# Even layer of a two-block transformer kernel: another order for transposes, compression steps and the start of the output projection

**Trace summary.** One profiled execution on the slowest core, in us unless ns is written; L12 is line 12 of the kernel. 1 busy time (PEld: TensorE's weight loads), 2 busy tenths in 40 slices (PEclk: granted clock), 3 DMA queues, 4 the chain that ended last, 5 costly groups with the idle time before them and its releaser, 6 DMA issues.

```text
span 2456.9 us, 45173 instructions
## 1 busy us (share of the span) xinstructions
PE 2359.7 (96%) x15676; PEld 2112.0 (86%) x15676; DVE 1742.9 (71%) x3162; ACT 1350.2 (55%) x2520; POOL 42.0 (2%) x86
## 2 busy tenths in 40 slices
PE   8999999999999999899999999999999989998988
PEld 7889998999988888899999899988888867776866
DVE  4656998999755555675999899856556667765464
ACT  4545555777554545445444677645555536744533
POOL 1000000000000000000000000000000000000010
PEclk9999999999999999999999999999999999999999
DMA  6344555444566666455556444566665642344533
GB/s 227 121 143 151 179 171 163 147 139 144 170 193 195 190 194 191 145 179 173 179 170 174 144 143 143 170 194 190 212 187 176 190 122 83 95 159 138 159 110 120
DMA packets 136825, 397.45 MB, mean 162 GB/s; under 512 B 12304, under 2 KB 13520, under 8 KB 135920
## 3 DMA queue, kind: packets, MB, share of 16 engines
q1 hardware_dynamic: 134144, 384.97, 51.9%
q0 software_dynamic: 2544, 10.67, 1.3%
HBM read 394.54 MB, written 1.05 MB: 161 GB/s over the span
## 4 chain that ended last, share of the span: by engine, by line
PE 69%; DVE 24%; issue 4%; ACT 2%; POOL 0%; DMA 0%; DVEq 0%; ACTq 0%; POOLq 0%; SPq 0%
PE bank L968 28%; PE bank L952 14%; PE bank L838 11%; DVE wl L1582 8%; PE bank L844 7%; PE bank L981 4%; DVE arena L1786 1%; DVE arena L1787 1%; DVE arena L1789 1%; DVE arena L1788 1%; PE bank L905 1%; PE bank L893 1%; ACT wh L1233 1%; PE bank L878 1%; DVE arena L1785 1%
## 5 line engine op out<-in xcount | busy, mean ns | idle before, releaser
L1582 DVE TENSOR_TENSOR wl<-raw,wh 128x1024 fp32r<-128x1024 f32 (+1 forms) x732 | 893.8, 1222 | 516.1 <-ACT wh L1233 502.3
L1233 ACT ACTIVATE wh<-raw 128x1024 fp32r<-128x1024 f32 (+1 forms) x732 | 771.7, 1055 | 643.5 <-PE bank L968 340.1
L952 PE MATMUL bank<-xh,wh 128*128 128x256 f32 x2048 | 512.4, 288 | 0.0
L952 PE MATMUL bank<-xl,wh 128*128 128x256 f32 x2048 | 501.7, 283 | 0.0
L952 PEld LDWEIGHTS bank<-xh,wh 128*128 128x128 f32 x2048 | 392.0, 191 | 1.3 <-issue 0.2
L952 PEld LDWEIGHTS bank<-xl,wh 128*128 128x128 f32 x2048 | 392.8, 192 | 0.0
L952 PE MATMUL bank<-xh,wl 128*128 128x256 f32 x2048 | 293.2, 286 | 13.3 <-DVE wl L1582 13.3
L952 PEld LDWEIGHTS bank<-xh,wl 128*128 128x128 f32 x2048 | 262.8, 191 | 20.8 <-DVE wl L1582 19.2
L968 PE MATMUL bank<-wh,gl 128*128 128x512 f32 x1024 | 274.4, 390 | 1.7 <-DVE gl L1908 1.7
L968 PE MATMUL bank<-wh,gh 128*128 128x512 f32 x1024 | 274.1, 389 | 0.5 <-ACT gh L1391 0.5
L968 PE MATMUL bank<-wl,gh 128*128 128x512 f32 x1024 | 273.8, 389 | 0.0
(11 more groups left out here) (279 smaller groups left out, 2737.5 us busy)
## 6 DMA issues: line engine op xcount, KB each, us to landing
raw<-in_w_upT SPq DMA_DIRECT2D x256, 512.0 KB, 3.6
raw<-in_w_down SPq DMA_DIRECT2D x256, 512.0 KB, 4.3
raw<-in_l_w_in SPq DMA_DIRECT2D x84, 512.0 KB, 3.6
raw<-in_peer_w_query SPq DMA_DIRECT2D x32, 512.0 KB, 3.8
raw<-in_l_w_out SPq DMA_DIRECT2D x28, 512.0 KB, 3.7
raw<-in_attn_w_qkv SPq DMA_DIRECT2D x24, 512.0 KB, 4.3
raw<-in_conv_w_in SPq DMA_DIRECT2D x24, 512.0 KB, 3.8
arena<-in_na_bias POOLq DMA_DIRECT2D x4, 1024.0 KB, 5.9
```

What stands on the lines that cost most here:

```text
L952: last = pe.matmul(banks[b][:, 0:SEQ], lhsT=w[part][:, k, :], rhs=x_in[xp][:, k, :], start=(k == 0 and part == 0 and xp == 0), stop=(k == ...
L1233: act.activation(wh[:, n % SPLIT, 0:kts * cols], raw[:, n % RAW, 0:kts * cols], ACT.Copy)\
L1582: tt(wl[:, n % SPLIT, 0:kts * cols], raw[:, n % RAW, 0:kts * cols], wh[:, n % SPLIT, 0:kts * cols].bitcast(F32), ALU.subtract).then_inc(lo ...
```

**Starting point.**

| | before |
|---|---|
| median of 3 runs | 2457.4 us |
| profiled execution, its own time | 2458.76 us |
| its span in the profile | 2456.9 us |
| mean granted TensorE clock | 0.987 |
| TensorE busy | 2359.7 us (96%) |
| VectorE busy | 1742.9 us (71%) |
| ScalarE busy | 1350.2 us (55%) |
| DMA, mean | 162 GB/s |

**Computes.**

```python
def even_layer(x, mem_n, cos, sin, ...):
    h = rms_norm_2(x, norm_g)
    (nq, nkc, nvc, nks, nvs, nkw, nvw, ng, nz, mq, mk, mv, mz, eq, ez) = _split(h @ w_in, EVEN_SPLITS)
    kc = nsa_compress(rot(nkc), pe_k, w1_k, w2_k)      # blocks of 32 rows -> silu(. @ w1) @ w2
    vc = nsa_compress(heads(nvc), pe_v, w1_v, w2_v)
    gates = jax.nn.sigmoid(ng + gate_b).reshape(Bsz, T, NSA_BRANCHES, NSA_HEADS)
    # compressed, selected and window branch, 8 heads each, summed with the gates
    a_out = nsa_attention(rot(nq), kc, vc, rot(nks), heads(nvs), rot(nkw), heads(nvw), gates)
    b_out = moba_attention(rot(mq), rot(mk), heads(mv))       # 8 heads
    m_out = memory_attention(heads(eq), mem_n, w_mem_kv)      # 4 heads
    y = jnp.concatenate([a_out * jax.nn.silu(nz), b_out * jax.nn.silu(mz),
                         m_out * jax.nn.silu(ez)], axis=-1) @ w_out
    return x + y
```

**Change tried.** The plan of the even layer is another, the S steps of the first heads lie elsewhere, and the last three groups of gated rows are transposed between units of the output projection (`even_yT` is the body of the old `yT` branch). The order of the banks follows the plan.

```diff
@@ -177,18 +177,21 @@
 EVEN_COLS = ((EVEN["nkc"], 512), (EVEN["nq"], 512), (EVEN["nkw"], EVEN["nz"] - EVEN["nkw"]), (EVEN["mq"], 512),
              (EVEN["mk"], 512), (EVEN["mv"], 512), (EVEN["eq"], 512), (EVEN["nz"], 512), (EVEN["mz"], 512))
 EVEN_PLAN = {
-    (0, 3): [("vc", 0), ("rope", 0), ("rope", 1)], (1, 0): [("even_T", 0), ("cmp_blocks", 0), ("rope", 2)],
-    (1, 1): [("even_T", 1), ("cmp_blocks", 1), ("rope", 3)], (1, 2): [("hid", 0), ("even_T", 2)], (1, 3): [("hid", 1), ("rope", 4)],
-    (2, 0): [("hid", 2), ("rope", 5)], (2, 1): [("hid", 3)], (2, 2): [("cmp_hidden", 0), ("even_T", 3), ("even_T", 4)],
-    (2, 3): [("kvc", 0), ("kvc", 1), ("rope", 6), ("gates", 0)], (3, 0): [("cmp_S", 0), ("cmp_S", 1), ("rope", 7), ("cmp_max", 0)],
-    (3, 1): [("cmp_softmax", 0)], (3, 2): [("even_T", 5), ("cmp_T", 0)], (3, 3): [("cmp_O", 0), ("cmp_O", 1), ("rope", 8)],
-    (4, 0): [("rope", 9)], (4, 2): [("even_T", 6), ("even_T", 7)], (4, 3): [("rope", 10)], (5, 0): [("rope", 11)],
-    (5, 2): [("even_T", 8), ("even_T", 9)], (6, 3): [("silu", 2)], (7, 0): [("even_T", 10)], (7, 3): [("silu", 0)],
-    (8, 0): [("nsa_y", 0)], (8, 1): [("yT", 0), ("yT", 1)], (8, 2): [("y_low", 0), ("y_low", 1)], (8, 3): [("silu", 1)],
-    (9, 0): [("mem_y", 0), ("moba_y", 0), ("yT", 2), ("y_low", 2), ("yT", 3), ("y_low", 3), ("yT", 4), ("y_low", 4)],
+    (0, 3): [("vc", 0), ("rope", 0), ("rope", 1)], (1, 0): [("rope", 2)], (1, 1): [("even_T", 0), ("cmp_blocks", 0)],
+    (1, 2): [("even_T", 1), ("cmp_blocks", 1)], (1, 3): [("hid", 0), ("rope", 3), ("rope", 4)],
+    (2, 0): [("hid", 1), ("rope", 5)], (2, 1): [("hid", 2), ("even_T", 2)], (2, 2): [("hid", 3), ("even_T", 3), ("even_T", 4)],
+    (2, 3): [("cmp_hidden", 0), ("rope", 6), ("gates", 0)], (3, 0): [("kvc", 0), ("kvc", 1), ("rope", 7)],
+    (3, 1): [("cmp_S", 0), ("cmp_S", 1), ("cmp_max", 0)], (3, 2): [("cmp_softmax", 0), ("even_T", 5)],
+    (3, 3): [("cmp_T", 0), ("rope", 8)], (4, 0): [("cmp_O", 0), ("cmp_O", 1), ("rope", 9)],
+    (4, 3): [("even_T", 6), ("even_T", 7), ("rope", 10)], (5, 0): [("rope", 11)],
+    (5, 3): [("even_T", 8), ("even_T", 9)], (6, 3): [("silu", 2)], (7, 0): [("even_T", 10)], (7, 3): [("silu", 0)],
+    (8, 0): [("nsa_y", 0)], (8, 2): [("yT", 0), ("yT", 1), ("y_low", 0), ("y_low", 1)], (8, 3): [("silu", 1)],
+    (9, 0): [("mem_y", 0), ("moba_y", 0), ("ahead", 1), ("late_yT", 2), ("y_low", 2), ("ahead", 2),
+             ("late_yT", 3), ("y_low", 3), ("late_yT", 4), ("y_low", 4)],
 }
+EVEN_LATE = {0: (2,), 1: (3, 4)}
 EVEN_YT = (0, 1, 4, 2, 3)
-EV_S = (14, 15, 16, 17, 18, 18, 19, 20, 21, 21, 22, 22, 23, 23, 24, 24,
+EV_S = (15, 16, 17, 18, 19, 19, 20, 20, 21, 21, 22, 22, 23, 23, 24, 24,
         25, 25, 26, 26, 27, 28, 28, 29, 30, 31, 32, 33)
 EV = [(kind, a) for n in range(37) for kind, lag in (("S", 0), ("T", 1), ("O", 2)) for a in range(len(EV_S)) if EV_S[a] + lag == n]
 
@@ -429,7 +432,9 @@
                             J.add(kind, ring="other")
 
         add_jobs("even_in", len(chunk_end["even_in"]), EVEN_PLAN)
-        J.add("even_out", 4, own=False, ring="projection")
+        J.add("even_out", 2, own=False, ring="projection")
+        J.add("even_yT", 3, ring="other")
+        J.add("even_out", 2, own=False, ring="projection")
         J.add("norm_odd", 2, ring="other")
         add_jobs("odd_in", len(ODD_CHUNKS), ODD_PLAN)
         J.add("odd_yT", 9); J.add("odd_out", 4, own=False)
@@ -1098,11 +1103,15 @@
                                     wait_read(pe, J.of("even_in", 2 * 5 + t))
                             attention("ev", EV, ev_heads, head_base["ev"], [i])
                     elif kind == "yT":
-                        j, g = take("even_yT", k), EVEN_YT[k]
-                        pe.wait_ge(y_ready, (1, 1, 2, 3, 4)[k])
-                        for q, src in enumerate(ev_y_src[i][:, t, :] for i in (2 * g, 2 * g + 1) for t in range(TT)):
-                            last = pe.transpose(bank(j)[:, q * P:(q + 1) * P], src, ident[:])
-                        done(last, j)
+                        even_yT(k)
+
+            def even_yT(k):
+
+                j, g = take("even_yT", k), EVEN_YT[k]
+                pe.wait_ge(y_ready, (1, 1, 2, 3, 4)[k])
+                for q, src in enumerate(ev_y_src[i][:, t, :] for i in (2 * g, 2 * g + 1) for t in range(TT)):
+                    last = pe.transpose(bank(j)[:, q * P:(q + 1) * P], src, ident[:])
+                done(last, j)
 
             def odd_steps(c, u):
 
@@ -1198,9 +1207,15 @@
                     project("even_in", "N", x_in, k=2 * c, after=lambda u: even_steps(c, u), ready=norm_parts("even"))
                 else:
                     even_steps(c, 0)
+            def out_unit(u):
+                for k in EVEN_LATE.get(u, ()) if c == 0 else ():
+                    even_yT(k)
+                if c == 1 and u == EVEN_TURN:
+                    turn("odd", "even", (0, 1))
+
             for c in range(2):
                 project("even_out", "N", ev_out, EVEN_OUT // P, k=2 * c, ready=lambda k0: split_ready("even_yT", k0 // 2 + 1),
-                        after=lambda u: c == 1 and u == EVEN_TURN and turn("odd", "even", (0, 1)))
+                        after=out_unit)
 
             for c in range(len(ODD_CHUNKS)):
                 project("odd_in", "N", x_in, k=2 * c, after=lambda u: odd_steps(c, u), ready=norm_parts("odd"))
@@ -1435,8 +1450,10 @@
                     if kind == "even_T" and k > 1:
                         g = EVEN_T_TILES[k] - (EVEN_T_TILES[k] > 6)
                         evac(eT[:, 2 * g:2 * g + 2, :].rearrange("p a b -> p (a b)"), J.of("even_T", k))
-                    elif kind == "yT":
+                    elif kind in ("yT", "late_yT"):
                         split_x("even_yT", ev_out, some=[k])
+                    elif kind == "ahead":
+                        highs(first_unit["even_out"] + k)
                     elif kind == "hid" and k == 3:
                         j = J.of("hid")
                         src = bank(j)[0:HEAD, 0:64].rearrange("p (a x) -> p a x", a=2)[:, :, 0:2 * N_CMP]
@@ -2190,6 +2207,8 @@
                             tell(tt(z, z, moba_o[:, :, 256 * i:256 * (i + 1)], ALU.mult), y_ready, 3 + i)
                     elif kind == "y_low":
                         split_low("even_yT", ev_out, 5, [k])
+                    elif kind == "ahead":
+                        lows(first_unit["even_out"] + k)
 
             def even_heads(c, u):
 
```

**Effect.** The edit hardly moved the run time (-0.31%).

| | before | after |
|---|---|---|
| median | 2457.07 us (8 runs) | 2449.84 us (8 runs, 2446.3 to 2452.9) |
| ratio | | 0.9969, 95% interval 0.996 to 0.9978 |
| profiled execution, its own time | 2458.76 us | 2447.42 us |
| its span | 2456.9 us | 2445.5 us |
| mean granted clock | 0.987 | 0.989 |

The change makes the kernel faster by 7.2 us. The forecast was 16.4 us (2457.4 to 2441), with a range of 2434 to 2449 us that the measured time misses by 0.8 us.

What follows compares the result with a forecast made beforehand. TensorE was taken to bound the kernel (96% busy). Removed waits and low clock, 17.7 us, plus 1.5 us of smaller waits less 2.5 us of new ones gave 16.7 us: 2457.4 to 2441 us, range 2434 to 2449 us.

Steps and rivals of the forecast that it cites:

- The output projection keeps its whole gain: Even layer's end: the 3.5 us wait for gated rows goes entirely, since the first two units need only split rows.
- The waits for rotations (5.8 us) and for the softmax (3.0 us) go: Even layer, TensorE's transposes: projection units ahead and one between compression steps were to remove waits of 5.8 and 3.0 us.
- New waits of about 2.5 us in all: TensorE, arriving earlier, meets VectorE at compressed scores, softmax and second pair of rotations, losing about 2.5 us in all.
- 1.8 us for each clock dip removed: Around each of the even layer's three large TensorE waits, a lowered clock costs 1.8 us; 5.4 us for three.
- TensorE meeting a VectorE near its limit: Even layer: VectorE as second limit, busy 32.80 of 40 us from 2040 to 2080, so not all the gain comes.
- Packing the heads: Even layer's first heads: started a unit later and packed tighter, named beside VectorE's limit; no size of its own.

Runs made afterwards that it cites:

- front part: New plan of transposes, rotations, compression and heads, with gated rows and output projection as in the kernel before: 2457.24 us against 2457.21, ratio 1.0.

**Why the prediction was wrong.**

The main cause of the measured outcome is the output projection. With only its part of the change made, the kernel took 2450.1 us against 2457.2, a ratio of 0.9971; with only the rest made it took 2457.2 us, a ratio of 1.0. The first two units of the output projection need only rows that were split before, and fill the time in which ScalarE and VectorE finish the last gated rows. The rest of the change was to give about 10 us (5.8 and 3.0 us of waits and 3.6 us of low clock, less 2.5 us of new waits); up to the last transpose of rotated rows it gave 1.7 us in the trace, and nothing in the time.

- **The output projection keeps its whole gain: right.** The prediction had 3.5 us of wait and 1.8 us of low clock. In the traces the stretch from the last rotated transposes to the residual went from 65.9 to 59.5 us, 6.4 us, and the eight microseconds around the start of the output projection, at a clock of 0.76 before, are at 1.00.
- **The waits for rotations (5.8 us) and for the softmax (3.0 us) go: right.** They are 0.5 and 0.7 us after the change, and the clock behind the first is full.
- **New waits of about 2.5 us in all, at the compressed scores, the softmax and the second pair of rotations: this is the step that failed.** Of the three places the first was right and far too small: the wait at the compressed scores alone is 5.2 us (0.8 us before). The longest of the others, 5.1 us in the third step of the attention heads (1.7 us before), stood in no term of the sum. All waits of the layer but those at the gated rows and the output projection went from 16.6 to 15.3 us together.
- **The price of the clock behind a new wait was left out of the sum.** The prediction counted 1.8 us for each clock dip removed and nothing for one added. Behind the 5.2 us wait the 32 small matmuls of the scores took 6.15 us, as against 3.29 before, and the projection unit after them 5.3 us, as against 2.9 for one at full clock. 4.4 us of more wait, 2.9 and 2.4 us are 9.7 us; before the change there was a slow unit there too (4.4 us), which takes off 1.5. So 8.2 us went in one place, and the stretch from the start of the layer's projection to the transpose behind the scores, 61.4 us before, is still 61.1 us.
- **The reason given, TensorE meeting a VectorE near its limit, was wrong at that place.** VectorE idled 2.66 us while TensorE waited for it. It stood behind ScalarE, which waited 3.44 us for the branch gates' addition and then loaded the sigmoid's table (1.28 us) before splitting the next unit; the copies of the compressed keys came after that unit. Before the change the same chain ended behind the copies and did not hold the scores; VectorE idled 2.67 us for it all the same, ahead of the softmax. With the gates moved behind the copies the wait was 2.3 us, the stage 3.6 us shorter and the median 2445.8 us; with two rotations moved too, the wait was 1.2 us, the stage 4.8 us shorter and the median 2445.5 us. The ratios (0.9956 with 0.9939 to 0.9973, 0.9946 with 0.9929 to 0.9962) lie below the change's 0.9969 (0.996 to 0.9978), but the intervals overlap; that the wait is this chain's is shown by the traces, that the time follows it in full is not.
- **Packing the heads cost nothing that can be seen.** With the heads spaced as before, the third steps' waits fell from 5.1 to 1.7 us and other waits, most of them for ScalarE, rose, 7.7 to 8.2 us in sum; the ratio stayed (0.9966 against 0.9969). Which engine sets the pace among the heads is not shown: in the stretch of the longest of these waits VectorE was busy 27.28 of 32.85 us.
- **A term that no wait shows.** Behind the even layer the same work with the same waits took 272.2 us of one profiled execution and 277.0 us of others, at granted clocks of 1.00 and 0.95 in its first 100 us. The front part's own 2.2 us of its trace is lost in that, and a forecast to a few microseconds has to carry it in its range.

The Trainium skill, "ScalarE: Activation LUTs", section "What ACT_TABLE_LOAD costs", puts a table load at about 1283 ns; the trace agrees, 1.28 us.

**What to carry to other kernels.**

When a step is moved behind another unit of work to hide its wait, follow every engine's list from the producer to the consumer in the new order, since engines that work in order put unrelated steps (here a gate's table load and the split of a weight unit) between the two. Where rows of a reduction are ready in parts, begin the reduction with the ready ones: that part paid in full here and alone. Price a new TensorE wait as the wait plus what follows it at the low clock, which was as long again in this case (2.9 and 2.4 us behind a wait of 5.2 us).

**What the runs showed of the hardware.**

A wait of 5.2 us at the compressed scores was followed by a granted clock of 0.51 from 2014 to 2022 us, the lower of the two levels (1.2 GHz), with TensorE busy throughout. The slow stretch does not go by the length of the wait: with the wait cut to 1.2 us the scores still took 4.63 us, as against 3.29 at full clock, and before the change, behind a wait of 0.8 us, they ran at full clock but the unit after them took 4.4 us instead of 2.9.

Behind the even layer, in one and the same place of the plan, a wait of 2.06 us was followed by pairs of matmuls of 1.05 us in the profiled execution before the change, and a wait of 2.05 us by pairs of 0.62 us in the one after it. Runs of one and the same kernel fell into two groups about 5 us apart (2446.3 to 2448.2 us at a mean clock of 0.989, 2451.5 to 2452.9 us at 0.986 to 0.987). The Trainium skill, "TensorE: Matmul & The Clock Gate", section "What's actually happening", says that how many matmuls are slow at a kernel's start varies from run to run of the same kernel, because the activity monitor runs freely of it; the two waits of 2.06 and 2.05 us, in the middle of a kernel, are in keeping with that.
